# Encoder layer on eight cores: the first attention quarter runs from a table of items instead of a list of phases, the shuffles of gated channels move from SyncE's queue to GpSimd's, and the up-projection casts move behind the projection stage

**Profile.** How to read it: one execution, slowest core, us unless ns; L and a number is a source line. 1 busy time by engine, 2 the same in 40 slices (tenths; PEclk the granted TensorE clock), 3 DMA queues, 4 the chain that set the end, 5 groups by cost and what they waited for, 6 DMA issues and landing times.

```text
span 2284.3 us, 47407 instructions; the slowest of 8 cores (2252.4 to 2284.3 us)
## 1 busy us (share of the span) xinstructions
PE 1691.1 (74%) x16774; PEld 890.1 (39%) x16774; DVE 1101.1 (48%) x1994; ACT 1450.9 (64%) x1745; POOL 317.1 (14%) x211
## 2 busy tenths in 40 slices
PE   1646544558767676888898968989988889985756
PEld 1434433435544443544333434434433334442222
DVE  2545543441355342136774265665245766236763
ACT  1746744447767777776676668778776777773320
POOL 2223322310153320011000020000002000002000
PEclk9778777779787787578999999999998999998978
DMA  9757557045223422341223621212531222542326
GB/s 224 187 97 178 128 121 143 6 80 76 39 58 115 117 83 75 112 149 57 61 72 101 191 86 52 62 56 85 166 121 47 61 66 62 168 146 74 106 87 213
DMA packets 136502, 235.82 MB, mean 103 GB/s; under 512 B 24464, under 2 KB 80048, under 8 KB 135252
## 3 DMA queue, kind: packets, MB, share of 16 engines
q1 hardware_dynamic: 119044, 187.66, 27.2%
q0 software_dynamic: 17232, 45.13, 10.8%
HBM read 236.41 MB, written 34.09 MB: 118 GB/s over the span
## 4 chain that ended last, share of the span: by engine, by line
PE 46%; DVE 23%; ACT 11%; issue 9%; DMA 8%; SPq 2%; DVEq 1%; POOL 1%; ACTq 0%; POOLq 0%
PE ps L927 12%; PE ps L914 11%; PE ps L1177 9%; DMA arena<-x_rot 6%; PE ps L1199 6%; ACT arena L1970 4%; DVE arena L1254 2%; DVE arena L1744 2%; PE ps L829 2%; DVE arena L1746 1%; PE ps L980 1%; DVE arena L1755 1%; PE ps L1117 1%; ACT arena L1865 1%; SPq L501 1%
## 5 line engine op out<-in xcount | busy, mean ns | idle before, releaser
L1970 ACT ACTIVATE arena<-ps 128x1024 bf16<-128x1024 f32 x1024 | 1012.4, 1026 | 290.6 <-PE ps L914 282.1
L914 PE MATMUL ps<-arena 64*128 64x512 bf16 x2048 | 444.9, 430 | 211.1 <-ACT arena L1970 204.1
L927 PE MATMUL ps<-arena 128*128 128x65 bf16 x8192 | 470.6, 205 | 36.2 <-DVE arena L1445 36.0
L927 PEld LDWEIGHTS ps<-arena 128*128 128x128 bf16 x8192 | 339.6, 103 | 312.3 <-issue 311.8
L1177 PE MATMUL ps<-arena 128*128 128x512 bf16 x1408 | 369.3, 394 | 25.7 <-DVE arena L1746 23.4
L914 PEld LDWEIGHTS ps<-arena 64*128 64x128 bf16 x2048 | 104.1, 94 | 466.2 <-issue 442.9
L1199 PE MATMUL ps<-arena 128*128 128x512 bf16 x704 | 179.4, 386 | 30.6 <-DVE arena L1755 20.8
L1846 ACT ACTIVATE arena<-arena 128x8 f32<-128x8 f32 (+6 forms) x127 | 37.8, 298 | 240.8 <-DVE arena L1259 108.6
L1177 PEld LDWEIGHTS ps<-arena 128*128 128x128 bf16 x1408 | 122.0, 100 | 144.5 <-issue 51.9
L770 POOL DMA_DIRECT2D out<-arena x16 | 8.8, 548 | 1056.4 <-DVE arena L1799 1056.4
L1746 DVE SCALAR_TENSOR_TENSOR arena<-ps,arena 128x510 f32<-128x510 f32 x176 | 131.8, 749 | 18.7 <-DVE arena L1744 0.5
(11 more groups left out here) (145 smaller groups left out, 1817.8 us busy)
## 6 DMA issues: line engine op xcount, KB each, us to landing
arena<-wup_s SPq DMA_DIRECT2D x220, 256.0 KB, 2.7
arena<-wdn_s SPq DMA_DIRECT2D x176, 256.0 KB, 3.3
arena<-x_rot SPq DMA_DIRECT2D x32, 1024.0 KB, 11.1
wup_s<-w_up_p POOLq DMA_DIRECT2D x4, 2816.0 KB, 29.3
arena<-w_dn_p SPq DMA_DIRECT2D x22, 512.0 KB, 3.9
arena<-w_ada_p POOLq DMA_DIRECT2D x8, 1024.0 KB, 11.1
arena<-x_rot SPq DMA_DIRECT2D x16, 512.0 KB, 3.2
x_s<-arena POOLq DMA_DIRECT2D x16, 512.0 KB, 3.0
```

The lines of the kernel that those rows point to most:

```text
L914: mm = e.matmul(ps[:, 2 * (G % 2) + kv, :], lhsT=kT[hp, kt * 128:(kt + 1) * 128], rhs=qT[hp, qb, :], start=True, stop=True)
L927: mm = e.matmul(ps[:, 4 + kv, j * 65:(j + 1) * 65], lhsT=P[G % NP][:, kv, j * 128:(j + 1) * 128], rhs=Vx[:, kt, kv, :], start=(kt == 0 and ...
L1970: e.activation(out=P[G % NP], in_=ps[:, 2 * (G % 2):2 * (G % 2) + 2, :], func=AF.Exp, scale=0.125).then_inc(S("exp_rdy"), 1)
```

**Old kernel.**

| | us |
|---|---|
| three runs | 2351.14, 2356.19, 2283.06 (median 2351.14) |
| the profiled execution, its own time | 2285.97 |
| its span on the slowest core (core 4) | 2284.3 |
| spans of the eight cores | 2252.4 to 2284.3 |
| TensorE, VectorE, ScalarE, GpSimd busy in the span | 1691.1, 1101.1, 1450.9, 317.1 |

**Reference program.**

```python
u = adaln_modulate(x, shift1, scale1)
q, k, v, glu = jnp.split(u @ w_in[l], split_cols, axis=-1)
q = apply_axial_rope(rms_norm(q, q_norm_g[l]), rope)      # 8 heads of 64
k = apply_axial_rope(rms_norm(k, k_norm_g[l]), rope)      # 2 heads
attn = rms_norm(gqa_attention(q, k, v), attn_out_g[l])
a, g = jnp.split(glu, 2, axis=-1)
h = depthwise_conv(a * jax.nn.sigmoid(g), conv_dw_w[l], conv_dw_b[l])   # width 31
h = jax.nn.silu(layer_norm(h, conv_ln_g[l], conv_ln_b[l])) @ w_conv_pw2[l]
h = rms_norm(h, conv_out_g[l])
mixed = jnp.concatenate([attn, h], axis=-1) @ w_o[l]
x = layer_norm(ALPHA * x + gate1 * mixed, ln1_g[l], ln1_b[l])
u = adaln_modulate(x, shift2, scale2)
val, gt = jnp.split(depthwise_conv(u @ w_up[l], ffn_dw_w[l], ffn_dw_b[l]), 2, axis=-1)
x = layer_norm(ALPHA * x + gate2 * ((gelu(gt) * val) @ w_down[l]), ln2_g[l], ln2_b[l])
```

**Patch.**

1. `first_quarter()` builds a table: for each kind of piece the item (0 to 255) at which it stands. Each engine's generator is stepped once an item and does the pieces of its kind there. A(c) is cut into 16 pieces of 9 products, every second item; evacuations, statistics, the rsqrt, the tanhs, the transposes each have an item of their own, some items behind what they wait for. The extra rows' phases are cut in quarters. `conv_z` and the tanhs are done row by row.
2. PSUM: all convolution chunks take bank 6, all else of window 0 takes bank 7; each bank counts its own uses (`banks()`).
3. `shuffle` moves word for word from SyncE's program to GpSimd's, behind the rope units of each position.
4. The four `cast_wup` leave the projection stage and stand before the folds 0, 6, 12 and 18. `pw2` is loaded behind the first two `wl`. The loads of `wl` and the folds stand in one row without ticks.
5. `mini_exp` waits for `c_rep` (which is written first) instead of all of `dg`; a tanh of tile c also waits for the output of tile c - 1.

```diff
+    for h, s in enumerate((18, 25, 35, 41, 47, 53, 59, 65)):
+        put(s, "M", h)
+        put(s + 1, "Mx", h)
+    for c in range(5):
+        b = 36 + 40 * c if c < 4 else 196
+        if c < 4:
+            for i in range(16):
+                put(b + 2 * i, "A", c, i // 4, i % 4, 4)
+            for j in range(4):
+                put(b + 8 * j + 7, "Ax", c, j)
+            stats, rs, zn, th = b + 32, b + 35, b + 36, b + 38
+            zT, gap, r2, cT = b + 42, 5, b + 64, b + 70
...
@@ prog_sp
-                if p >= 1:
-                    for k in GS[p - 1]:
-                        shuffle(*k)
-            for k in GS[NPOS - 1]:
-                shuffle(*k)
-            for b in range(2):
-                e.wait_ge(S(f"h_mv{b}"), HMV[NGP][b])
-            e.wait_ge(S("hx_mv"), 16 * 32)
             stage_end(e, "sp", 1)
@@ prog_pool
+            for p in range(NPOS):
+                for r in range(NRU):
+                    if RPOS[r] == p:
+                        rope_pool(r)
+                if p >= 1:
+                    for k in GS[p - 1]:
+                        shuffle(*k)
+            for k in GS[NPOS - 1]:
+                shuffle(*k)
+            for b in range(2):
+                e.wait_ge(S(f"h_mv{b}"), HMV[NGP][b])
+            e.wait_ge(S("hx_mv"), 16 * 32)
+            stage_end(e, "pool", 1)
-            for r in range(NRU):
-                rope_pool(r)
-                for i in range(4):
-                    if r == KUNIT[(3, 6, 9, 12)[i]]:
-                        cast_wup(i)
...
-            for _ in job_conv():
-                pass
-            while fold[0] < 30:
+            for h in range(2, 8):
+                load_wl(h)
+            for i in range(30):
+                if i in (0, 6, 12, 18):
+                    cast_wup(i // 6)
                 fold_one()
@@ prog_pe
+            def job_first():
+                for s in range(256):
...
+                    for c, k, part, parts in pieces("A", s):
+                        conv_chunk(c, k, part, parts)
+                    for c, t in pieces("zT", s):
+                        conv_zT(c, t)
+                    for c, t in pieces("pw", s):
+                        conv_pw(c, t)
+                    for c, t in pieces("cT", s):
+                        conv_cT(c, t)
+                    yield
-            window(0, CONV_TICKS, job_conv())
+            window(0, 256, job_first())
@@ prog_act, mini_exp
-                    e.wait_ge(S("dg_rdy"), 4)
+                    e.wait_ge(S("crep_rdy"), 1)
```

More of the change, by code:

```diff
@@ L165, with banks @@
 USE = number_uses()
+def banks():
+    bank, count, prev, last, seen = [], [], [], {}, {}
+    tail0 = USE[("aT", 3, 3)]
+    for key, u in USE.items():
+        if key[0] in ("miniS", "miniV"):
+            b = 6 + key[1]
+        elif key[0] == "cv":
+            b = 6
+        elif key[0] in ("miniW", "md", "zT", "pw", "cT"):
+            b = 7
+        elif u < tail0:
+            b = 6 + u % 2
+        else:
+            b = (6, 7, 0, 1, 2, 3)[(u - tail0) % 6]
+        bank.append(b)
+        prev.append(last.get(b))
+        seen[b] = seen.get(b, 0) + 1
+        count.append(seen[b])
+        last[b] = u
+    return bank, count, prev
+BANK, COUNT, PREV = banks()
 def build_program():
@@ L681, in prog_pool @@
             load_wl(1)
+            e.dma_start(out=pw2, in_=pw2_d).then_inc(S("pw2_in"), 16)
             fold = [0]
@@ L1626, in prog_dve @@
-            window(0, CONV_TICKS, job_conv())
+                for s in range(256):
+                    for (h,) in pieces("Mx", s):
+                        mod_late(h)
+                    for _ in pieces("norm", s):
+                        mini_norm()
+                    for _ in pieces("mout", s):
+                        mini_out()
+                    for _ in pieces("Wx", s):
+                        mini_evac()
+                    for c, k in pieces("Ax", s):
+                        conv_evac(c, k)
+                    for (c,) in pieces("st", s):
+                        conv_stats(c)
+                    for (c,) in pieces("zn", s):
+                        conv_zn(c)
+                    for c, t in pieces("z", s):
+                        conv_z(c, t)
+                    for c, t in pieces("hp", s):
+                        conv_hp(c, t)
+                        conv_ms(c, t)
+                    for (c,) in pieces("out", s):
+                        conv_out(c)
+                    yield
```

348 lines of the change are left out of this document (159 added, 189 removed).

**After the run.** Faster: a run takes 3.6% less time than it did.

Four runs of the changed kernel gave a median of 2200.4 us (2190.9 to 2203.0), beside four of the kernel before on the same chip, 2317.1 us (2278.2 to 2356.2). The ratio is 0.964, 95% interval 0.959 to 0.969: 3.6% faster. Some executions show the cores of one die at a lower granted clock and take some per cent longer; they are left out of every ratio here (two of the four before), E7's means are over its undisturbed cores 0 to 3 alone, and E3's, over all eight, hold some of this. Forecast were 2212 us and -3.2%. The profiled execution's slowest core is core 4 again, with a span of 2199.0 us, 85.3 us less than before.

The account below looks back on a forecast made before the run. Latency was taken as the bound: dependent steps in a row, engine after engine, with no engine full. 2286.0 - 53.4 (projection stage) - 20.9 (window 0) = 2211.7, say 2212 us, -3.2%; range 2175 to 2268.

Parts of the forecast that it names:

- Casts out of the projection stage: Projection stage: moving the four casts out removes three stalls before the statistics of x, -53.4 us.
- The cadence of position 8: Projection stage: 9.7 us between query and key rope without waits; positions 4, 10 and 13 should come near it.
- Shuffles off SyncE's queue, and onto GpSimd's in the stage: Projection stage: x loads in time either way, GpSimd's blocks hidden at 0.75 us an issue; 0 us for each.
- D: Rival, chance 0.07: GpSimd's shuffle issues are far dearer, a net loss at 1.7 us each; 2347 us at 1.8.
- The barrier: Projection stage's end: 48 uncovered issues, 36 us, and 2 to land; barrier opens 31 us after the first scores.
- Item 25 and the first fold: Start of window 0: item 25 at 57 us, first fold at 116 us after the first scores, bounds 100 to 132.
- The pace of the attention: Rest of window 0: 191 items at 1.5 us, 287 us, ending 403 us after the first scores.
- The folds with casts: Window 0: folds take 293 us, with 7 for the first cast and 69 for three others, ending at 412 us.
- Window 0 as a whole: Window 0: 412 us instead of 432.9, -20.9 us, ended by the folds 9 us behind the attention.
- A: Rival, chance 0.20: window 0 gains nothing, folds ending at 444 or attention at 445; +12 us, total 2245.
- B: Rival, chance 0.08: projection stage's x loads stay late for another reason, half of the 53 us returns; total 2239.
- C: Rival, chance 0.15: window 0's folds end at 361, attention at 371, casts costing 10 us each; -62 us, total 2171.

Follow-up runs that it names:

- E7: E4 with the 22 folds of w_down cut to 32 of 1024 columns, all loads and stores kept; ratio 0.960 to the kernel before.
- E3: E2 with the casts back in the projection stage, leaving the table, the banks and what goes with them; ratio 0.974 to the kernel before.
- E1: The kernel before with only the four casts moved before folds 0, 6, 12 and 18; ratio 0.978 to the kernel before.
- E11: The changed kernel with the halo's DMAs and the last block of 16 shuffles back on SyncE; ratio 0.958 to the kernel before.
- E2: The changed kernel with all shuffles back on SyncE's queue; ratio 0.955 to the kernel before.
- E9: E6 with a tile's rows 3 items apart instead of 5, last transposes at every item; ratio 0.967 to the kernel before.
- E10: E6 with the lags between dependent steps of tiles 0 to 3 taken away; ratio 0.964 to the kernel before.
- E8: E6 with each convolution chunk cut in 2 pieces of 18 products instead of 4 of 9; ratio 0.954 to the kernel before.
- E5: The kernel before with only the casts' access pattern changed to rows of 4 KB; ratio 0.992 to the kernel before.
- E6: E2 with the casts' access pattern changed to rows of 4 KB; 2175.8 us, ratio 0.952 to the kernel before.
- E4: The changed kernel with a second load buffer for the folds; ratio 0.964 to the kernel before.

**Why the prediction was right, and where it was off.**

**Casts out of the projection stage: right.** -53.4 forecast, -55.0 on core 4, -49.4 as the mean of the cores, -47 in E1 (mean). The cadence of position 8, read as what is left when the wait is gone, was what came.

**Shuffles off SyncE's queue, and onto GpSimd's in the stage: right.** Both 0, and E11 shows it by itself. I took 0.75 us an issue; it is 0.54, under the bounds' lower end of 0.56, and none of the 160 on any core took over 0.63. So D, with its point at 1.7 us, is refuted. The Trainium skill has a DMA from GpSimd grow from 620 to 3100 ns beside a `tensor_copy` of VectorE, which holds the port that the two engines share (SBUF — State Buffer, on the two sides of SBUF). I had applied that figure to a VectorE that is merely busy, and to the issue. Here VectorE ran statistics, products and reductions beside the blocks, and copies of 16 columns at most, and 16 issues in a row took 8.59 us; a long copy beside them was not tried, so the page's case stays untested.

**The barrier: right in size, one term missing.** Forecast 31 us after the first scores, measured 28.1. The 48 issues took 27 us, not 36, and the drain of GpSimd's queue, which I had left out altogether (2 us to land), took 5.3 us. Two errors that largely cancel, 9 us too much and 5 too little: the closeness of the sum is partly luck. What I did not put a price on was the move as such: E2 has the casts out of the stage too, and the barrier at 13 us. 14 to 20 us of the time were lost to it. All my cases had this loss within; none asked for it.

**Item 25 and the first fold: right.** 57 against 56.3 us, 116 against 113.8. I had named `dg`, which holds back M(0)'s evacuation; `dg` was done at 463.9 us. TensorE itself waits 12.8 us for a `wl` load before M(0) and is done with it at 462.4, so this second wait, which I did not name, came due 1.5 us before the first and cost next to nothing.

**The pace of the attention: right, a little dear.** 191 items at 1.50 us were forecast, ending at 403; they took 1.46 and ended at 391.8 (388.9 in the mean). The reasons were tested: lags and spread (E9, E10) carry it. My other reason, 9 products in place of 18, does not (E8), so that step of the prediction was wrong.

**The folds with casts: right side, mis-sized term.** 412 forecast, 402.6 measured. The term that was off is a load beside a cast: I took 23 us extra for each of three, and they took 16: the held load's fold waits 18.3, 19.4 and 18.2 us where 4.2 is usual, the one before it 4.9 to 6.2. I had also thought the load issued in the same moment as the cast to be the one held, with a price from the x load beside a cast; it is the next, and so this step of the mechanism was wrong though its size was near. Where I charged 7 us for cast 0, 17.0 - 3.7 = 13 us were paid. With the issues that is 63; the remaining 7 of the 70.5 us (78 forecast) are spread over the other loads.

The fair-turns reading of the Trainium skill (DMA: Bandwidth & Descriptors, Queues, rings and completion order), by which I estimated that a load beside a cast takes twice its time, would have made the three casts 13 us; they cost some 48 (16.7 + 16.5 + 14.7 over the usual 4 us a load). The page's turns go by packet, not by time, and E5's rows show the cast's packets to be ten times larger before the edit than after it; with smaller ones, the x loads' waits fell by a third. So much agrees in kind. That the size of the packets is the cause of the hold is not shown: in E6 the same small packets still left two loads late at each of the last two casts, with waits of 12 to 14 us.

**Window 0 as a whole.** -20.9 forecast, -30.3 on core 4: the sum was 9.4 us too dear from that, and 1.6 us from the first term. That the folds end the window is true for four cores of eight. I had argued from core 4 alone; the others show that the two ends lie within 13 us of each other, with the folds ending last on four cores, so that what shortens only the folds (E4) could not pay. My expectation for E4 made this very error after the result was known.

**The rivals.** A (nothing gained in window 0) and B (the projection keeps its waits) are refuted by the table above. C had the ends at 361 and 371. E2 and E6 come to such times (374 and 372, 370 and 372), but by another way: by the shuffles on SyncE, while their casts cost as much as here and not C's 10 us each.

**What to carry to other kernels.**

Price each part of a change against its own absence, not only in the sum: here one of three parts lost 14 to 20 us inside a gain of 82. Work that an engine issues behind its last real work before a barrier has no cover, and on GpSimd's software queue a drain is added. In a loop two buffers deep, as this one, where a piece stands among the items mattered (some items between a producer and its consumer, and between users of one bank), while its size mattered little; and before one end of a window is shortened, look at every core for which end it is.

**What was not expected of the hardware.**

- GpSimd's `drain()` soon behind its own small DMAs took 5.3 us after the last had landed; with the last of them moved to SyncE (E11) the barrier opened 1.6 us behind SyncE's last issue on core 4.
- GpSimd issued small DMAs (16 KB) in 0.54 us each beside a working VectorE, SyncE in 0.64 to 0.69 us.
- A cast of 2.88 MB from DRAM to DRAM went as 144 packets of 20 KB in the mean or 1424 of 2 KB, by how the rows were written; the issue took 0.57 or 1.10 us, the landing 29.3 or 36.1 us.
- A cast's first packet moved 3.4 to 4.4 us after its issue at the folds 6, 12 and 18. A load issued 0.1 us behind the cast was hardly touched (its fold waited 4.9 to 6.2 us, 4.2 is usual); the load issued 8 to 12 us after the cast was held about until it was done, some 14 us late.
- VectorE's operation at L1564 took 1201 ns in the mean beside whole folds on GpSimd and 690 ns beside thin ones (E7, core 4); yet E7's ratio is only 0.004 under E4's, and their intervals touch.
